# A decoder block's last projection: every second chunk in seven products, half of its low part by an accumulating transfer

### What does this kernel compute?

```python
def reference(x, norm_mix, w_in, ..., norm_ffn, w_gate, w_up, w_down, norm_final):
    ...
        hf = rmsnorm(x, norm_ffn[l])
        act = jax.nn.silu(jnp.einsum('bsd,df->bsf', hf, w_gate[l])) * jnp.einsum('bsd,df->bsf', hf, w_up[l])
        x = x + jnp.einsum('bsf,fd->bsd', act, w_down[l])
    return rmsnorm(x, norm_final)
```

### Which lines change?

The chunks that go in seven products are now 3, 5, 7, 9, 11, 13, 15 and 17 of each half, eight where there were six. For those from 5 on (14 chunks in both halves), VectorE writes only the first half of `w_lo`; for the second half ScalarE writes the negated high part, and GpSimd issues a transfer that reads the same 512 KB of `w_down` from HBM again and adds it. TensorE takes the products that read that half last in the chunk and waits for the transfer ahead of them. The staged parts of `act` get a third slot and are staged one chunk earlier, `t_hi` may be rewritten when the chunk's high products are done, and two more sets of `act` forms get a place.

```diff
-DOWN_S = (3, 6, 9, 12, 15, 18)
+DOWN_S = (3, 5, 7, 9, 11, 13, 15, 17)
...
+        a_slot_of = [(at(f"a_hi{b}", [P, 2, SEQ], F32R, hi), at(f"a_lo{b}", [P, 2, SEQ], F32R, lo))
+                     for b, (hi, lo) in enumerate(((LATE_F, LATE_F + AT), (LATE_F + 2048, LATE_F + AT + 2048),
+                                                   (R1 + 4096, R1 + 6144)))]
...
+        ADDED = [g * DN + s for g in range(2) for s in (5, 7, 9, 11, 13, 15, 17)]
...
                 sp.wait_ge(lo_split, chunk.count(1 - RAW_SLOTS))
+                if is_added(c - RAW_SLOTS):
+                    sp.wait_ge(lo_negated, ADDED.index(c - RAW_SLOTS) + 1)
...
+            def low_added(c):
+
+                k, col = c % DN * 2, c // DN * 2 * COLS
+                pool.wait_ge(lo_negated, ADDED.index(c) + 1)
+                nc.gpsimd.dma_start(w_lo[:, down_chunk(c).split, CH // 8:], w_down_k[:, k + 1, col:col + 2 * COLS],
+                                    accum_op=ALU.add).then_inc(lo_added, 16)
+
+            down_forms(0)
+            for c in range(1, 2 * DN):
+                if c + 2 in DOWN_S[1:]:
+                    down_forms(DOWN_S.index(c + 2))
+                if is_added(c):
+                    low_added(c)
...
             def stage(c):
                 if c >= 2:
-                    act.wait_ge(lo_used, down_chunk(c).count(-1))
+                    act.wait_ge(lo_used, down_chunk(c).count(-2))
...
                     act.wait_ge(t_step, turns * T_STEPS + T_STEPS)
-                    act.wait_ge(lo_used, s_chunk_before(c).count(1))
+                    act.wait_ge(hi_used, s_chunk_before(c).count(1))
+                    act.wait_ge(t_lo_done, turns)
                     copy(t_hi[:], t_raw[:].rearrange("p u n -> p (u n)")).then_inc(t_hi_done, 1)
                 split(chunk)
-                stage(c)
+                if is_added(c):
+                    act.wait_ge(lo_used, chunk.count(1 - SPLIT_SLOTS))
+                    copy(w_lo[:, chunk.split, CH // 8:], w_raw[:, chunk.raw, CH // 8:], scale=-1.0).then_inc(lo_negated, 1)
+                if c + 1 < 2 * DN:
+                    stage(c + 1)
...
                     dve.wait_ge(t_hi_done, down_turns(c) + 1)
+                    dve.wait_ge(lo_used, s_chunk_before(c).count(1))
...
-                split(down_chunk(c))
+                chunk = down_chunk(c)
+                if is_added(c):
+                    dve.wait_ge(hi_split, chunk.count(1))
+                    dve.wait_ge(lo_used, chunk.count(1 - SPLIT_SLOTS))
+                    V.tensor_tensor(w_lo[:, chunk.split, 0:CH // 8], w_raw[:, chunk.raw, 0:CH // 8],
+                                    w_hi[:, chunk.split, 0:CH // 8].bitcast(F32), ALU.subtract).then_inc(lo_split, 1)
+                else:
+                    split(chunk)
+                if c + 1 < 2 * DN:
+                    stage(c + 1)
...
                 pe.wait_ge(lo_split, chunk.count(1))
+                if is_added(c):
+                    parts = sorted(parts, key=lambda part: part[2] in (2, 3))
                 for n, part in enumerate(parts):
                     name = part[0]
+                    if is_added(c) and n == 4:
+                        pe.wait_ge(lo_added, 16 * (ADDED.index(c) + 1))
```

More of the change, by code:

```diff
@@ L298, in hybrid_block, with down_forms_of @@
         form_raw1 = at("form_raw1", [P, 12, P], F32, LATE)
-        a_hi, a_lo = at("a_hi", [P, 2, 2, SEQ], F32R, LATE_F), at("a_lo", [P, 2, 2, SEQ], F32R, LATE_F + AT)
+        a_slot_of = [(at(f"a_hi{b}", [P, 2, SEQ], F32R, hi), at(f"a_lo{b}", [P, 2, SEQ], F32R, lo))
+                     for b, (hi, lo) in enumerate(((LATE_F, LATE_F + AT), (LATE_F + 2048, LATE_F + AT + 2048),
+                                                   (R1 + 4096, R1 + 6144)))]
         ND = len(DOWN_S)
-        down_form_hi = at("down_form_hi", [P, 4 * ND, P], F32R, LATE_F + 4096)
-        down_form_lo = at("down_form_lo", [P, 4 * ND, P], F32R, LATE_F + AT + 4096)
+        ND_MAIN = min(ND, 6)
+        down_form_hi = at("down_form_hi", [P, 4 * ND_MAIN, P], F32R, LATE_F + 4096)
+        down_form_lo = at("down_form_lo", [P, 4 * ND_MAIN, P], F32R, LATE_F + AT + 4096)
+        down_more = [at(n, [P, 8, P], F32R, R1 + 8192 + 4096 * k) for k, n in enumerate(["down_more_hi", "down_more_lo"])]
+        def down_forms_of(part, d):
+            if d < ND_MAIN:
+                return (down_form_hi, down_form_lo)[part][:, 4 * d:4 * d + 4, :]
+            return down_more[part][:, 4 * (d - ND_MAIN):4 * (d - ND_MAIN) + 4, :]
         down_form_raw = at("down_form_raw", [P, 2, 4, P], F32, R1)
-        assert 4 * ND * P * 4 <= AT - 4096
+        assert 4 * ND_MAIN * P * 4 <= AT - 4096 and ND <= ND_MAIN + 2
         g_final = at("g_final", [P, D], F32, LATE)
@@ L383, in hybrid_block @@
         extra_out = sem("extra_out")
+        lo_negated, lo_added = sem("lo_negated"), sem("lo_added")
         x_picked, x_form_step, x_form_hi_done, x_form_lo_done = (sem("x_picked"), sem("x_form_step"),
@@ L434, in down_chunk, with is_added @@
             return Chunk(G_DOWN + c)
+        ADDED = [g * DN + s for g in range(2) for s in (5, 7, 9, 11, 13, 15, 17)]
+        def is_added(c):
+            return c in ADDED
         def is_down_s(c):
@@ L664, in down_forms @@
                                         op=ALU.add).then_inc(down_form_step, 1)
-            for d in range(ND):
-                down_forms(d)
+            def low_added(c):
[9 more added lines that the diff above has]
+                    low_added(c)
             for r in range(RT):
@@ L1069, in ffn_turn @@
                         stage(0)
+                        stage(1)
                     else:
@@ L1085, in stage @@
                 if c >= 2:
-                    act.wait_ge(lo_used, down_chunk(c).count(-1))
+                    act.wait_ge(lo_used, down_chunk(c).count(-2))
                 k = c % DN * 2
-                copy(a_hi[:, c % 2], actT[:, k:k + 2, :]).then_inc(a_hi_staged, 1)
+                copy(a_slot_of[c % 3][0][:], actT[:, k:k + 2, :]).then_inc(a_hi_staged, 1)
             def down_split(c):
@@ L1097, in down_split @@
                         act.wait_ge(down_form_step, 3 * (d + 1))
-                        copy(down_form_hi[:, 4 * d:4 * d + 4, :], down_form_raw[:, d % 2]).then_inc(
-                            down_form_hi_done, 1)
+                        copy(down_forms_of(0, d), down_form_raw[:, d % 2]).then_inc(down_form_hi_done, 1)
                     act.wait_ge(t_step, turns * T_STEPS + T_STEPS)
-                    act.wait_ge(lo_used, s_chunk_before(c).count(1))
+                    act.wait_ge(hi_used, s_chunk_before(c).count(1))
+                    act.wait_ge(t_lo_done, turns)
                     copy(t_hi[:], t_raw[:].rearrange("p u n -> p (u n)")).then_inc(t_hi_done, 1)
                 split(chunk)
-                stage(c)
+                if is_added(c):
[3 more added lines that the diff above has]
+                    stage(c + 1)
             def squares(r, n, at_sum):
@@ L1803, in stage @@
                 if c >= 2:
-                    dve.wait_ge(lo_used, down_chunk(c).count(-1))
+                    dve.wait_ge(lo_used, down_chunk(c).count(-2))
                 k = c % DN * 2
-                V.tensor_tensor(a_lo[:, c % 2], actT[:, k:k + 2, :], a_hi[:, c % 2].bitcast(F32),
-                                ALU.subtract).then_inc(a_lo_staged, 1)
+                hi, lo = a_slot_of[c % 3]
+                V.tensor_tensor(lo[:], actT[:, k:k + 2, :], hi[:].bitcast(F32), ALU.subtract).then_inc(a_lo_staged, 1)
             def down_split(c):
-                stage(c)
+                if c == 1:
+                    stage(1)
                 if is_down_s(c):
@@ L1815, in down_split @@
                         dve.wait_ge(down_form_hi_done, d + 1)
-                        V.tensor_tensor(down_form_lo[:, 4 * d:4 * d + 4, :], down_form_raw[:, d % 2],
-                                        down_form_hi[:, 4 * d:4 * d + 4, :].bitcast(F32),
+                        V.tensor_tensor(down_forms_of(1, d), down_form_raw[:, d % 2], down_forms_of(0, d).bitcast(F32),
                                         ALU.subtract).then_inc(down_form_lo_done, 1)
                     dve.wait_ge(t_hi_done, down_turns(c) + 1)
+                    dve.wait_ge(lo_used, s_chunk_before(c).count(1))
                     V.tensor_tensor(t_lo[:], t_raw[:].rearrange("p u n -> p (u n)"), t_hi[:].bitcast(F32),
                                     ALU.subtract).then_inc(t_lo_done, 1)
-                split(down_chunk(c))
+                chunk = down_chunk(c)
[8 more added lines that the diff above has]
+                    stage(c + 1)
             block_of = lambda t, r, n: t[:, r, n * COLS:(n + 1) * COLS]
@@ L2384, in tile @@
                         r = int(name[1]) - 1
-                        return (a_hi, a_lo)[part][:, c % 2, int(name[2]) - 1, r * P:(r + 1) * P]
-                    n = 4 * DOWN_S.index(c % DN) + ("D1", "S1", "S2", "S4").index(name)
```

(4 more changed lines are left out.)

### What does the profiler show before the change?

The page is one execution under the profiler, slowest core; times in us unless marked ns, Lnnn a source line. Parts: engine busy times, 40 slices in busy tenths (PEclk is TensorE's granted clock), DMA queues, the critical chain, the costliest instruction groups (busy, mean ns, idle before and its releaser), DMA issues.

```text
span 1685.1 us, 19963 instructions
## 1 busy us (share of the span) xinstructions
PE 1672.5 (99%) x7509; PEld 1382.2 (82%) x7509; DVE 1460.9 (87%) x1291; ACT 925.2 (55%) x800; POOL 69.7 (4%) x67
## 2 busy tenths in 40 slices
PE   9999999999999999999999999999999999999997
PEld 7888888888888888888888888888888888888886
DVE  6999657589999999988987499999999999898887
ACT  6656444455545555555544466565656555655554
POOL 1000311000000000000000000000000000230000
PEclk9999999999999999999999999999999999999999
DMA  9456565556576655656655555656665666566653
GB/s 376 154 202 213 181 190 179 189 188 236 200 220 233 215 200 200 202 197 200 200 184 216 181 193 200 200 200 200 200 200 201 202 201 203 188 205 218 224 193 107
DMA packets 124497, 340.89 MB, mean 202 GB/s; under 512 B 7436, under 2 KB 7564, under 8 KB 123784
## 3 DMA queue, kind: packets, MB, share of 16 engines
q1 hardware_dynamic: 122592, 334.68, 59.1%
q10 hardware_dynamic: 1832, 5.22, 1.0%
HBM read 333.60 MB, written 2.10 MB: 199 GB/s over the span
## 4 chain that ended last, share of the span: by engine, by line
PE 93%; DVE 3%; issue 1%; DMA 1%; ACT 1%; ACTq 0%; POOL 0%; POOLq 0%; DVEq 0%; SPq 0%
PE ps L2017 13%; PE ps L2008 13%; PE ps L2009 13%; PE ps L2313 9%; PE ps L2315 9%; PE ps L2319 8%; PE ps L2397 4%; PE ps L2396 4%; PE ps L2401 4%; PE ps L1931 4%; PE ps L1932 4%; PE ps L1940 4%; DVE w_lo L1169 1%; PE ps L2038 1%; PE ps L2039 1%
## 5 line engine op out<-in xcount | busy, mean ns | idle before, releaser
L1169 DVE TENSOR_TENSOR w_lo<-w_raw,w_hi 128x2048 fp32r<-128x2048 f32 x307 | 707.2, 2305 | 81.5 <-ACT w_hi L675 80.7
L675 ACT ACTIVATE w_hi<-w_raw 128x2048 fp32r<-128x2048 f32 (+1 forms) x311 | 588.2, 1896 | 342.8 <-PE ps L2009 118.7
L2008 PE MATMUL ps<-w_hi,xT_hi 128*128 128x512 f32 x540 | 210.7, 390 | 0.0
L2009 PE MATMUL ps<-w_hi,xT_lo 128*128 128x512 f32 x540 | 210.2, 389 | 0.0
L675 ACT ACTIVATE t_hi<-t_raw 128x1536 fp32r<-128x1536 f32 x55 | 81.9, 1489 | 128.1 <-PE ps L2319 87.1
L2017 PE MATMUL ps<-w_lo,xT_hi 128*128 128x512 f32 x540 | 144.5, 390 | 0.2 <-DVE w_lo L1169 0.2
L2313 PE MATMUL ps<-w_hi,fT_hi 128*128 128x512 f32 x356 | 140.8, 396 | 0.8 <-DVE w_lo L1169 0.8
L2315 PE MATMUL ps<-w_hi,fT_lo 128*128 128x512 f32 x356 | 138.9, 390 | 0.0
L2017 PEld LDWEIGHTS ps<-w_lo,xT_hi 128*128 128x128 f32 x540 | 101.2, 188 | 22.1 <-DVE w_lo L1169 1.2
L2008 PEld LDWEIGHTS ps<-w_hi,xT_hi 128*128 128x128 f32 x540 | 101.5, 188 | 21.5 <-issue 0.4
L2009 PEld LDWEIGHTS ps<-w_hi,xT_lo 128*128 128x128 f32 x540 | 101.4, 188 | 21.0
(11 more groups left out here) (459 smaller groups left out, 3167.9 us busy)
## 6 DMA issues: line engine op xcount, KB each, us to landing
w_raw<-in_w_in SPq DMA_DIRECT2D x126, 1024.0 KB, 4.9
w_raw<-in_w_gate SPq DMA_DIRECT2D x88, 512.0 KB, 3.7
w_raw<-in_w_up SPq DMA_DIRECT2D x88, 512.0 KB, 4.5
w_raw<-in_w_down SPq DMA_DIRECT2D x44, 1024.0 KB, 5.2
w_raw<-in_w_branch_b SPq DMA_DIRECT2D x16, 1024.0 KB, 5.0
w_raw<-in_w_branch_a SPq DMA_DIRECT2D x16, 1024.0 KB, 5.1
w_raw<-in_w_out SPq DMA_DIRECT2D x16, 1024.0 KB, 5.1
late<-nat ACTq DMA_DIRECT2D x6, 448.0 KB
```

Source lines behind the costliest of these rows:

```text
L675: copy = lambda o, i, **kw: nc.scalar.activation(o, i, ACT.Copy, **kw)
L1169: V.tensor_tensor(w_lo[:, chunk.split, :], w_raw[:, chunk.raw, :], w_hi[:, chunk.split, :].bitcast(F32), ALU.subtract).then_inc(lo_split, 1)
L2008: T.matmul(ps[:, banks[name], :], tile(0, t), moving(0, u), start=begins, stop=False)
L2009: last = T.matmul(ps[:, banks[name], :], tile(1, t), moving(0, u), start=False, stop=False)
```

### What were the times without the change?

| | before |
|---|---|
| median of three runs | 1687.25 us (1686.5 to 1688.8) |
| the profiled execution's own time | 1686.9 us |
| its span in the profile | 1685.1 us |
| TensorE (PE) busy | 1672.5 us, 99% |
| VectorE (DVE) busy | 1460.9 us, 87% |
| ScalarE (ACT) busy | 925.2 us, 55% |
| GpSimd (POOL) busy | 69.7 us, 4% |
| granted TensorE clock | 0.999 |
| chain of waits, share of PE | 93% |

### What was predicted before the run?

The prediction took TensorE to bound the last projection: -2.7 us for matmuls saved, +1.5 for VectorE, +2 for the transfer, about +1 us, so 1688 us. Range 1684 to 1705 us; chances faster 0.06, same 0.49, slower 0.45.

### What happened to the run time?

Run time went up by 1.3%.

The changed kernel takes 1708.68 us (1706.68 to 1710.88) against 1687.35 us before it: 21.3 us more, a ratio of 1.013 (95% interval 1.0118 to 1.0143). The forecast was 1688 us, no change, with a range to 1705 us.

The account below looks back on a forecast made before the run.

Parts of the forecast that it names:

- TensorE bounds the stage and 12 matmuls are worth 2.7 us: Last projection: TensorE is busy 40 of 40 us, so 12 fewer matmuls of 0.225 us save 2.7 us, 0.16%.
- VectorE has nothing left in the first half, 1.5 us: First half: VectorE's work fills 10.0 of a chunk pair's 10.1 us; 0.2 us lost in each of seven pairs, 1.5 us.
- I expect it to come just in time, with 0.2 us lost in some of 14 chunks, 2 us together: Accumulating transfer: about 6.5 us left for issue and transfer, a 1 MB load lands after 5.2 us; 2 us lost together.
- The strongest way to the other side: Slower case: transfer takes 8 us, TensorE waits 1.5 us in each of 14 chunks, 21 us, ending at 1705; slower given 0.45.

### Why was the prediction wrong?

**The main cause.** TensorE waits for the accumulating transfer, which lands after the products that need it are due: in the profiled execution 11 of 14 chunks wait, 17.1 us, and after four of the waits the clock is at its lower level, which gives away 6.8 us more; the 12 matmuls saved return 2.7 us. It is shown from both sides: with the same transfers sent to a place that nothing reads, so that TensorE need not wait for them, the kernel took 1688.56 us, 1.9 us more than the kernel before (19.4 of the 21.3 us are gone); without them it took 1685.04 us, 1.4 us less than the kernel before.

**TensorE bounds the stage and 12 matmuls are worth 2.7 us: right.** With the transfer and most of GpSimd's sums left out, the changed kernel was 2.6 us faster than the kernel before.

**VectorE has nothing left in the first half, 1.5 us: right in size, in part by luck.** The prediction took VectorE for full at 10.0 us of work of its own in a pair of chunks that lasts 10.1 us. It was full (without the transfer it was busy for 39.73 us from 1480 to 1520 us, and TensorE still for all 40), and TensorE's weight loads waited for it, 1.4 us in four times. But the reason is one that the prediction did not have: with most of GpSimd's sums left out too, these waits were gone and the time fell from 1685.04 to 1683.86 us, 1.2 us. VectorE's instruction on half the low part was estimated at 1.17 us; alone it takes 1.22, beside GpSimd's sums 1.67, in the changed kernel 2.39 us. The page "SBUF — State Buffer" of the Trainium skill states (Who interferes with whom) that a VectorE instruction with two inputs in SBUF contends with a GpSimd instruction that reads SBUF; these times agree with that.

**"I expect it to come just in time, with 0.2 us lost in some of 14 chunks, 2 us together": this is the step that failed.** The prediction left about 6.5 us for the issue and the transfer and took 5.2 us, the landing of a 1 MB load, as its measure. What it put at 2 us measured 17.1 us of waits and, behind them, 6.8 us of lower clock. Three things were off:

1. The time that is left. In the second half it was right: a transfer issued at 1620.13 us was wanted 6.4 us later. In the first it was shorter: a transfer issued at 1493.36 us was wanted at 1498.4, 5.0 us later, because ScalarE's high part of the weight sums began at 1488.82 us, when VectorE had the sums ready, 2.4 us after TensorE was through with the earlier chunk's high products (about 1486.4). The full VectorE, which I had priced by itself, thus moved the transfer's start in this chunk.
2. The transfer's own length. Adding 512 KB takes 5.5 us from issue to landing at best and 5.9 us in the median; a plain copy of the same bytes takes 4.4 us in the median. With the plain copy in its place the kernel took 1689.97 us, so 18 of the 21.3 us hang on the adding. I had noted that the bytes are also read back, and gave that no time.
3. What else is in the queue. In the second half every other transfer is issued within 0.1 us of a 1 MB load, the first of them beside two; these four land after 8.4 to 10.4 us, and theirs are all of that half's waits, 10.5 of the 17.1 us. The last transfer of the first half, issued 2.4 us behind one load and 1.6 us ahead of another, landed 9 us later and TensorE waited 2.0 us for it. With the loads into the slots of chunks with a transfer held back until the transfer had landed, the kernel took 1700.89 us, 7 us better and no more; the loads, then issued in pairs, met the next transfer instead.

**The strongest way to the other side** named the right wait, and in the sum nearly its size, but not the way it came about: it had the transfer take 8 us and TensorE wait 1.5 us in each of 14 chunks, 21 us in all. Measured were 5.9 us in the median, and 17.1 us over 11 waits of 0.3 to 4.1 us; that 17.1 + 6.8 = 23.9 us come close to 21 is luck. The range ended at that price, 1705 us, without the 1.5 us for VectorE that the prediction's own sum had (21 + 1.5 - 2.7 ends at 1707 us), and it had no term for the clock after a wait, 6.8 us; that is why the time lies outside it. The case should have had more weight: 6.5 us for GpSimd's issue and an adding transfer, in a queue that was 64% busy, left little room when a plain 1 MB load took 5.2 us.

### What carries over to other kernels?

A transfer that an engine waits for has to be priced from issue to landing, in the queue as it will be, against the time between its earliest start and its first use; here 5.9 us in the median, and 8.4 us or more beside a load, against 5.0 to 6.4 us lost 21 us, although the same transfers without the wait cost 3.3 us. Look also at what else is released at that moment: here a load, freed by VectorE's half of the low part, was issued within 0.1 us of the transfer. And a wait on a TensorE that had none costs more than its length when the clock falls behind it, here 1.7 us more after four of 11 waits.

### What did the runs show of the hardware?

- An accumulating transfer of 512 KB from HBM into SBUF held the DMA engines 1.9 times as long as a plain copy (27.5% against 14.4% of 16 engines over 20 us) and landed 1.5 us later in the median (5.9 against 4.4 us).
- TensorE's clock was at its lower level, 1.2 GHz, for a while after four of its 11 waits for the transfer; each of the four, after waits of 2.04 to 4.12 us, gave away 1.7 us beside the wait itself (granted clock 0.72 to 0.83 over windows of 6 to 10 us).
- The same transfer issued within 0.1 us of a 1 MB load, four times of 14, landed after 8.4 to 10.4 us.
- VectorE's subtraction of two SBUF tensors, 128x1024, took 1.22 us alone and 1.67 to 2.39 us beside GpSimd's sums.
